# A hybrid decoder step on 8 cores: packed tables and eight row slots in stage one, weights laid out by panel, two sample tokens for eight

## The edit

`DEC`, the number of sample tokens that each core carries, goes from 8 to 2, and so all tiles of 1032 columns become 1026 wide. In stage one the 13 parameter transfers become one from a packed table, and the three loads of low-rank weights one. The ring for rows of `ada_w` has eight slots; rows 4 to 7 take the place of x, two token blocks each, and wait for those blocks to be turned and squared. VectorE normalises the first half of the tokens ahead of the low-rank weights, and takes one low part over from GpSimd. TensorE does the last four rows behind the second spread, and 20 filling matmuls for 10. The weights of keys, values and receptances are stored panel by panel, each partition's 4 KB in one piece. The packing is done on the host in the same way as the other tables. The diff, with some context and three small pieces (a wait's count, two tile sizes) left out:

```diff
@@ -16,7 +16,7 @@
 SEQ = 1024
-DEC = 8
+DEC = 2
 NV = 1 + DEC
@@ -184,12 +184,13 @@
             net.sprev, net.pend, net.step_cols = keep("sprev", [128, DB, DEC]), keep("pend", [128, DB, NCH]), keep("step_cols", [128, DB, 5 * DEC])
+            keep("below_mixed", [128, 640])
             with ExitStack() as mixed:
...
                 with ExitStack() as under:
-                    net.xrow = under.enter_context(nc.sbuf_tensor("x_rows", [128, DB, D], F32))
-                    net.first_ring = under.enter_context(nc.sbuf_tensor("ada0_ring", [128, 4, Ada.GROUP], F32))
+                    net.first_ring = under.enter_context(nc.sbuf_tensor("x_rows", [128, DB, Ada.GROUP], F32))
+                    net.xrow = net.first_ring[:, 0:DB // 2].rearrange("p a (t d) -> p (a t) d", d=D)
                 net.XH, net.XL = (mixed.enter_context(nc.sbuf_tensor(f"hx{n}", [128, DB, 1 + TOK], F32R)) for n in "HL")
@@ -309,31 +310,31 @@
-    def __init__(self, net, ctx, tag, slots=4, strips=1, strip=None, ring=None, acc=None, accT=None):
+    def __init__(self, net, ctx, tag, slots=4, strips=1, strip=None, ring=None, acc=None, accT=None, first=0):
         nc = net.nc
-        self.net, self.slots = net, slots
+        self.net, self.slots, self.first = net, slots, first
         sem = lambda name: net.semaphore(f"{tag}_{name}")
...
         self.accT = ctx.enter_context(nc.psum_tensor(f"{tag}_accT", [128, 4, 128], F32)) if accT is None else accT
-        self.s_w = [sem(f"w{k}") for k in range(slots)]
+        self.s_w = [sem(f"w{k}") for k in range(4)]
         self.s_used, self.s_acc, self.s_strip, self.s_accT, self.s_mod = sem("used"), sem("acc"), sem("strip"), sem("accT"), sem("mod")
...
-        sp.wait_ge(self.s_used, g * DB + k + 1)
+        sp.wait_ge(self.s_used, g * DB + k + 1 + self.slots - len(self.s_w))
         w = self.net.io["ada_w"][layer, k * 128:(k + 1) * 128, column:column + self.GROUP]
-        sp.dma_start(self.ring[:, k % self.slots, :], w).then_inc(self.s_w[k % self.slots], 16)
+        sp.dma_start(self.ring[:, (k + self.first) % self.slots, :], w).then_inc(self.s_w[k % len(self.s_w)], 16)
...
     def row(self, pe, g, k):
-        s = k % self.slots
-        pe.wait_ge(self.s_w[s], g * 16 * (DB // self.slots) + 16 * (k // self.slots + 1))
+        s, n = k % self.slots, len(self.s_w)
+        pe.wait_ge(self.s_w[k % n], g * 16 * (DB // n) + 16 * (k // n + 1))
         for q in range(4):
-            ins = pe.matmul(self.acc[32 * q:32 * q + 32, :], self.net.csil[:, k, :], self.ring[:, s, 512 * q:512 * q + 512], start=(k == 0), stop=(k == DB - 1), tile_position=(0, 32 * q), skip_group_check=True)
+            ins = pe.matmul(self.acc[32 * q:32 * q + 32, :], self.net.csil[:, k, :], self.ring[:, (s + self.first) % self.slots, 512 * q:512 * q + 512], start=(k == 0), stop=(k == DB - 1), tile_position=(0, 32 * q), skip_group_check=True)
         ins.then_inc(self.s_used, 1)
@@ -382,9 +383,9 @@
-def panel_of(w, m):
-
-    return w[:, bass.ds(m, 128)].rearrange("(k p) m -> p k m", p=128)
+def panel_of(panels, p):
+
+    return panels[p].rearrange("p (k m) -> p k m", m=128)
@@ -428,7 +429,7 @@
         wide = ctx.enter_context(nc.psum_tensor("f_wide", [128, NT, 512], F32))
-        ada = Ada(net, ctx, "ada0", ring=net.first_ring, accT=tp[0][:, 0:4, :])
+        ada = Ada(net, ctx, "ada0", slots=DB, ring=net.first_ring, accT=tp[0][:, 0:4, :], first=DB // 2)
         s_const, s_param, s_c, s_xs, s_shift, s_w = sem("const"), sem("param"), sem("c"), sem("xs"), sem("shift"), sem("w")
@@ -454,18 +455,15 @@
             sp.dma_start(crow[1:NV, :], io["c_sample"]).then_inc(s_c, 16)
-            sp.wait_ge(s_zero, 1)
-            for t, table in enumerate(PARAM_TABLES):
-                for name, n in table:
-                    at = PARAM_AT[name] - 128 * t
-                    ap = io[name]
-                    ap = ap.rearrange({1: "(r p) -> r p", 2: "a (r p) -> (a r) p", 3: "a b (r p) -> (a b r) p"}[len(ap.shape)], p=128) if name != "rw_rk" else ap.rearrange("a (b h) d -> (a b) (h d)", h=2)
-                    sp.dma_start(param_rows[at:at + n, t, :], ap).then_inc(s_param, 16)
+            sp.dma_start(param_rows[:], io["param_rows"].rearrange("(t p) x -> p t x", p=128)).then_inc(s_param, 16)
             for k in range(DB):
+                if k >= DB // 2:
+                    t = 2 * (k - DB // 2) + 1
+                    sp.wait_ge(s_tp, turn_of[t] + 1)
+                    sp.wait_ge(s_ss, t + 2)
                 ada.load_row(sp, 0, k, 0, 0)
                 if k == 3:
-                    for name, (at, n, _) in LORA_AT.items():
-                        sp.dma_start(cur[:, :, at:at + n], io[f"rw_{name}1"][0].rearrange("(k p) m -> p k m", p=128)).then_inc(s_w, 16)
+                    sp.dma_start(cur[:], io["lora_first"]).then_inc(s_w, 16)
             sp.wait_ge(s_ss, DB + 1)
@@ -489,11 +487,8 @@
-            for i, x in enumerate((prev, cur)):
-                pool.wait_ge(s_wh, i + 1)
-                if i:
-                    pool.wait_ge(s_wp, 4)
-                pool.tensor_tensor(net.lwL[:, 1 - i], x[:], net.lwH[:, 1 - i].bitcast(F32), ALU.subtract).then_inc(s_wl, 1)
+            pool.wait_ge(s_wh, 1)
+            pool.tensor_tensor(net.lwL[:, 1], prev[:], net.lwH[:, 1].bitcast(F32), ALU.subtract).then_inc(s_wl, 1)
             pool.wait_ge(s_mask, 16)
@@ -507,7 +502,7 @@
                 if what == "param":
-                    pe.wait_ge(s_param, 16 * sum(len(t) for t in PARAM_TABLES))
+                    pe.wait_ge(s_param, 16)
                     for t in range(3):
@@ -551,16 +546,15 @@
                     spread(0)
-                if what in (6, 7):
-                    row(what - 3)
-            row(5)
+                if what == 6:
+                    row(3)
             spread(1)
-            row(6)
-            row(7)
+            for k in range(4, DB):
+                row(k)
             ada.finish(pe, 0)
...
             ada.turn(pe, 0)
-            stay_awake(net, pe, ada.acc[:, 0:128], 10)
+            stay_awake(net, pe, ada.acc[:, 0:128], 20)
             pe.wait_ge(s_freeA, DB)
...
@@ -671,14 +665,13 @@
-            dve.memset(param_rows[:], 0.0).then_inc(s_zero, 1)
             dve.memset(ss[:], 0.0).then_inc(s_zero, 1)
...
             dve.tensor_tensor(crow, crow, csig, ALU.mult).then_inc(s_sil, 1)
-            dve.wait_ge(s_zero, 3)
+            dve.wait_ge(s_zero, 2)
             for what in ("c", "xs", "shift", 0):
@@ -693,20 +686,21 @@
             inverse(0)
-            for t in (5, 6):
+            for t in (5, 6, 7):
                 freed(t)
-            dve.wait_ge(s_w, 48)
+            mean(1)
+            normal(0)
+            inverse(1)
+            dve.wait_ge(s_w, 16)
             for name, (at, n, which) in LORA_AT.items():
...
                 dve.tensor_tensor(prev[:, :, at:at + n], cur[:, :, at:at + n], mix, ALU.mult).then_inc(s_wp, 1)
-            freed(7)
-            mean(1)
             dve.wait_ge(s_wp, 3)
             dve.tensor_tensor(cur[:], cur[:], prev[:], ALU.subtract).then_inc(s_wp, 1)
-            inverse(1)
-            normal(0)
             normal(1)
             dve.tensor_tensor(hx[:, :, 1 + SEQ:1 + TOK], X[:, :, SEQ:TOK], wide[:, 2, 0:DEC].unsqueeze(1).to_broadcast([128, DB, DEC]), ALU.mult).then_inc(s_xn, 1)
+            dve.wait_ge(s_wh, 2)
+            dve.tensor_tensor(net.lwL[:, 0], cur[:], net.lwH[:, 0].bitcast(F32), ALU.subtract).then_inc(s_wl, 1)
             dve.wait_ge(s_sil, 1)
...
@@ -835,7 +831,7 @@
             for p in range(2):
-                sp.dma_start(net.kraw[:, p], panel_of(io["rw_wk"][0], p * 128)).then_inc(s_kraw[p], 16)
+                sp.dma_start(net.kraw[:, p], panel_of(io["rw_panels"], p)).then_inc(s_kraw[p], 16)
             sp.wait_ge(s_oga, DB)
...
@@ -1104,8 +1100,7 @@
         def panel(p):
-            w = io[("rw_wk", "rw_wv", "rw_wr")[p // DB]][0]
-            return panel_of(w, (p % DB) * 128)
+            return panel_of(io["rw_panels"], p)
@@ -3103,8 +3098,7 @@
          ("wkv_prompt", (1, 1, HEADS, HD, HD)), ("wkv_sample", (HEADS, HD, HD)), ("shift_prompt", (1, 1, D)), ("shift_sample", (1, DEC, D))]
-SAME = ("norm1_g", "norm2_g", "ada_w", "ada_b", "rw_mix", "rw_wr", "rw_wk", "rw_wv", "rw_w0", "rw_w1", "rw_w2", "rw_a0", "rw_a1", "rw_a2",
-        "rw_g1", "rw_g2", "rw_kk", "rw_ka", "rw_rk", "rw_lnx_g", "rw_lnx_b", "at_sink")
+SAME = ("ada_w", "rw_w2", "rw_a2", "rw_g2", "at_sink")
@@ -3119,7 +3113,15 @@
     qkv, bias = np.asarray(inputs["at_wqkv"][0]), np.asarray(inputs["at_bqkv"])
-    same["at_bqkv"] = np.ascontiguousarray(np.concatenate([bias[:, order], bias[:, D:]], 1))
+    columns = {"at_bqkv": np.concatenate([bias[:, order], bias[:, D:]], 1)}
+    same["param_rows"] = np.zeros((128 * len(PARAM_TABLES), 128), np.float32)
+    for table in PARAM_TABLES:
+        for name, n in table:
+            a = np.asarray(columns[name] if name in columns else inputs[name])
```

(16 more changed lines are left out.)

## What the kernel has to compute

```python
def ada_params(c, w, b):
    m = jax.nn.silu(c) @ w + b
    ...

def pre_norm(x, g, shift, scale):
    return rms_norm(x, g) * (1 + scale) + shift

def rwkv7_time_mix(h, shift_prev, wkv_prev, mix, w_r, w_k, w_v, w_o, w0, w1, w2,
                   a0, a1, a2, g1, g2, k_k, k_a, r_k, lnx_g, lnx_b):
    prev = jnp.concatenate([shift_prev[:, None, :].astype(h.dtype), h[:, :-1]], axis=1)
    xx = prev - h
    xr, xw, xk, xv, xa, xg = [h + xx * mix[i] for i in range(N_MIX_VEC)]
    r = xr @ w_r
    k = xk @ w_k
    v = xv @ w_v
    w = -jax.nn.softplus(-(w0 + jnp.tanh(xw @ w1) @ w2)) - 0.5
    a = jax.nn.sigmoid(a0 + (xa @ a1) @ a2)
    g = jax.nn.sigmoid(xg @ g1) @ g2
    ...
    state, y = lax.scan(wkv7_step, wkv_prev.astype(f32), xs)
    ...
```

## Where the time went without the edit

| | before |
|---|---|
| time, median of 3 runs | 1120.9 us (1117.53 to 1122.57) |
| time of the profiled execution | 1121.29 us |
| its span, slowest core | 1119.4 us |
| spans of the 8 cores | 1106.0 to 1119.4 us |
| PE busy | 982.1 us (88%) |
| PE weight loads busy | 886.4 us (79%) |
| DVE busy | 627.3 us (56%) |
| ACT busy | 471.4 us (42%) |
| POOL busy | 122.7 us (11%) |
| moved by DMA | 247.51 MB, mean 221 GB/s |
| DMA packets | 166,328, of them 76,128 under 512 B |

### Profiler output for the unedited kernel

The page is one execution under the profiler, slowest core; times in us unless marked ns, Lnnn a source line. Parts: engine busy times, 40 slices in busy tenths (PEclk is TensorE's granted clock), DMA queues, the critical chain, the costliest instruction groups (busy, mean ns, idle before and its releaser), DMA issues.

```text
span 1119.4 us, 24104 instructions; the slowest of 8 cores (1106.0 to 1119.4 us)
## 1 busy us (share of the span) xinstructions
PE 982.1 (88%) x10166; PEld 886.4 (79%) x10166; DVE 627.3 (56%) x1113; ACT 471.4 (42%) x825; POOL 122.7 (11%) x119
## 2 busy tenths in 40 slices
PE   4479899998999977878887789999999998899996
PEld 3267598988899967866567688898888997799996
DVE  3564839788749974236446877565555636221223
ACT  5246967668322333333333446353535434320001
POOL 0351213112122220100002400000000000000000
PEclk9788999999999987999999898999898999988998
DMA  9841688999694998299987388758597423367873
GB/s 291 261 164 71 229 271 218 247 239 257 164 276 110 261 250 230 76 283 309 335 243 250 108 275 279 277 197 300 193 337 261 152 76 114 111 211 263 279 267 114
DMA packets 166328, 247.51 MB, mean 221 GB/s; under 512 B 76128, under 2 KB 125972, under 8 KB 158414
## 3 DMA queue, kind: packets, MB, share of 16 engines
q1 hardware_dynamic: 152476, 196.40, 56.4%
q10 hardware_dynamic: 9250, 27.84, 8.3%
q0 software_dynamic: 4496, 21.74, 5.8%
HBM read 199.80 MB, written 46.40 MB: 220 GB/s over the span
## 4 chain that ended last, share of the span: by engine, by line
PE 44%; DVE 6%; ACT 3%; issue 2%; DMA 1%; POOL 0%; DVEq 0%; ACTq 0%
PE t_acc L2630 14%; PE t_acc L2612 7%; PE t_acc L2613 7%; PE t_acc L2614 7%; PE c_pU L2045 2%; PE c_pG L2045 2%; PE t_aux L336 2%; PE c_pD L2045 2%; DMA c_panels<-in_ada_w 1%; PE c_pA L2045 1%; DVE c_W L2307 1%; ACT c_W L2202 1%; DVE c_S L2292 1%; DVE t_wL L2497 1%; DVE t_rs L2962 0%
## 5 line engine op out<-in xcount | busy, mean ns | idle before, releaser
L1434 PE MATMUL kvr_acc<-hxH,kvr_wH 128*128 128x344 f32 x312 | 103.0, 330 | 4.8 <-ACT kvr_work L1485 2.6
L2490 ACT ACTIVATE t_wH<-c_panels 128x1024 fp32r<-128x1024 f32 x76 | 79.8, 1050 | 52.9 <-PE t_acc L2614 52.9
L1436 PE MATMUL kvr_acc<-hxH,kvr_wL 128*128 128x344 f32 x312 | 99.8, 320 | 0.0
L1435 PE MATMUL kvr_acc<-hxL,kvr_wH 128*128 128x344 f32 x312 | 99.7, 320 | 0.0
L2612 PE MATMUL t_acc<-t_AL,t_wH 128*128 128x258 f32 x320 | 93.1, 291 | 4.1 <-DVE t_AL L2904 2.9
L2497 DVE TENSOR_TENSOR t_wL<-c_panels,t_wH 128x1024 fp32r<-128x1024 f32 x76 | 93.4, 1230 | 0.9 <-ACT t_wH L2490 0.9
L2614 PE MATMUL t_acc<-t_AH,t_wL 128*128 128x258 f32 x320 | 91.7, 286 | 0.0
L2613 PE MATMUL t_acc<-t_AH,t_wH 128*128 128x258 f32 x320 | 91.4, 286 | 0.0
L2612 PE MATMUL t_acc<-t_HL,t_wH 128*128 128x258 f32 x288 | 85.5, 297 | 2.3 <-DVE t_HL L2988 2.3
L2613 PE MATMUL t_acc<-t_HH,t_wH 128*128 128x258 f32 x288 | 84.4, 293 | 0.0
L2614 PE MATMUL t_acc<-t_HH,t_wL 128*128 128x258 f32 x288 | 84.2, 293 | 0.0
(11 more groups left out here) (461 smaller groups left out, 2304.3 us busy)
## 6 DMA issues: line engine op xcount, KB each, us to landing
c_panels<-in_tail_panels SPq DMA_DIRECT2D x78, 1024.0 KB, 6.2
t_ada_ring<-in_ada_w SPq DMA_DIRECT2D x24, 1024.0 KB, 8.7
c_panels<-in_ada_w ACTq DMA_DIRECT2D x16, 1024.0 KB, 12.1
ada_ring<-in_ada_w SPq DMA_DIRECT2D x8, 1024.0 KB, 16.5
scr_BK<-kvr_work SPq DMA_DIRECT2D x32, 256.0 KB, 5.4
hx_saved<-hx SPq DMA_DIRECT2D x8, 516.5 KB, 3.1
kvrb_hx<-hx_saved ACTq DMA_DIRECT2D x8, 516.5 KB, 6.1
scr_A<-lora_oa POOLq DMA_DIRECT2D x8, 516.0 KB, 3.2
```

The source lines that it names most:

```text
L1434: pe.matmul(out, wH[:, s, b, :], net.HH[:, b, t], start=(b == 0), stop=False)
L1435: pe.matmul(out, wH[:, s, b, :], net.HL[:, b, t], start=False, stop=False)
L1436: ins = pe.matmul(out, wL[:, s, b, :], net.HH[:, b, t], start=False, stop=(b == DB - 1))
L2490: act.activation(wH[:, t], ring[:, r, u % 2], ACT.Copy).then_inc(s_whi, 1)
```

## A guess before measuring

The prediction took stage one to end where VectorE's rows and the modulation meet, with serial work behind. 5.5 + 1.8 + 1.6 + 1.5 = 10.4 us off 1120.9 gave about 1110 us, range 1100 to 1118.

## On the chip

Slower: a run takes 8.6% more time than it did.

The changed kernel takes 1216.7 us (median of 4 runs, 1211.51 to 1231.98) against 1121.7 us before (median of 4, 1117.53 to 1124.84). The ratio is 1.0863, 95% interval 1.0819 to 1.0907: it is 8.6% slower. Medians here include a few runs in which one half of the chip was disturbed, while the ratios and the times given for single runs leave these out; as the kernel before itself took 1107.9 to 1127.8 us on the chips used, every ratio is to it on the same chip.

What follows compares the result with a forecast made beforehand.

Steps and rivals of the forecast that it cites:

- narrower rows make the transfers no slower, and save time: Transfers and matmuls with 1026 columns for 1032: 1.8 and 1.6 us off for columns, 1.5 us for shorter pieces and panels.
- shorter pieces and for panels: Stretch with the DMA engines 0.97 busy: shorter pieces elsewhere and panels in one piece for each partition save 1.5 us.
- the 2 and 6 columns fewer in the matmuls: 936 products of 344 columns lose 2, 1.9 ns each, 1.8 us; 192 of 264 lose 6, 8.2 ns each, 1.6 us.
- rows off the 32-byte grid might slow the scratch transfers: Scratch transfers, DMA engines 0.97 busy: rows of 1026 numbers eat the gain, ending at 1124 us; chance of slower 0.06.
- stage one ends 5.5 us earlier: End of stage one: VectorE's normalised rows and the modulation meet near 55.5 us, about 5.5 us earlier.
- the copy of x's block seven: Stage one, VectorE's branch: token block seven is copied at about 36.5 us, the start of the sum to 54.2.
- the steps took what the forecast gave them: VectorE's branch after block seven's copy: halves 8.7, products 2.4, difference and low part 4.6, small steps 2, ending at 54.2 us.
- The modulation's matmuls: Stage one's other branch: about 14 MB of inputs at 257 GB/s, in by 54 us, then 2 us of matmuls and copies.
- what follows is serial and keeps the gain: Everything behind stage one is serial, so the 5.5 us won there count in full in the kernel's time.
- Panels in one piece for each partition: Weight loads where the DMA engines are 0.97 busy: together with shorter pieces elsewhere, they save 1.5 us.

## Review

### Why the prediction was wrong

The forecast was 1110 us, a gain of 10.4; the kernel took 1216.7, a loss of 95.

The main cause of the measured outcome: with two sample tokens the rows of the scratch tensors in HBM are 1026 numbers, 4,104 bytes, laid end to end, so that neighbouring rows share a small unit of HBM (32 bytes fits the runs). Stores of 128 such rows landed one in 7.2 us, piled up behind one another, and so took 23.5 us from issue to landing, where those of 4,128-byte rows took 3.2. With two tokens alone, and nothing else of the change, the kernel took 1228.7 us beside 1127.8; with all of the change but the two tokens the ratio was 1.0003. With rows of the same 4,104 bytes set 64 bytes apart in the tensors of A and L (two of the low-rank results), the stores took 4.0 us and the ratio fell from 1.0863 to 1.0325; with these two written in whole units, 1.0137; with all seven tensors' rows starting on the grid as well, 1.0019 (0.9995 to 1.0044).

Point by point:

- **That narrower rows make the transfers no slower, and save time: wrong, the step that failed.** The sum took 1.5 us off for shorter pieces and for panels, and held no cost for rows off the 32-byte grid. The stores, 0.6% shorter, landed one in 7.2 us, where each had landed in about 3 before; with what waited for them that makes some 95 us lost, where the sum has 1.5 us won. For the 2 and 6 columns fewer in the matmuls the sum took another 3.4 us, worked out as time per column. The product of 342 columns took 331 ns after 330 for 344, and the one of 258 took 364 after 360 for 264. By the median the 2 columns saved 1 ns (319 for 320), where 1.9 were forecast; for the 6 columns the means of the other kernels scatter (352 ns for 264 with all of the change but the two tokens, 353 to 368 for 258 with the stores repaired), so no saving of 8 ns can be seen. Scaling a duration by its width did not give the matmul's time to a few ns, and was wrong altogether for the transfer. And the gain fails without the stores too: with them repaired the ratio was 1.0019 (0.9995 to 1.0044), while the forecast of 1110 us was a ratio of 0.990.
- **That rows off the 32-byte grid might slow the scratch transfers: named as the way to the other side, but sized at 14 us (1124 for 1110) with a chance of 6%.** Measured were some 95 us. It was placed in the stretch from 200 to 250 us, where the DMA engines were 0.97 busy. It struck from 100 to 160 us of the kernel before, where they were 0.50 busy from 100 to 140 and so seemed to have room: 16 stores with two slots each for A and L, for which ScalarE then waited 37.6 us and VectorE 45.6, and neither had before. The last of these stores went out 47.9 us later. What followed them, the store of G (the third low-rank result; 51.5 us for 10.3), and the first loads of the next stage, cost a further 34.8 us: together the 82.7 us by which the next stage's weights came later. Of what lies behind, the end of the scan is 101.6 us later (GpSimd's first fill for the attention stage starts at 737.67 us, for 636.08), and 5.5 us of that come back by the end, which leaves the 96.1 between the spans. G's read, 23.5 us for 13.1, is one of the slower transfers there; the rest was not taken apart.
- **That stage one ends 5.5 us earlier: right in direction, 2.4 us in size** (first scaled row at 59.32, for 61.71). The mis-sized term is the copy of x's block seven, taken at 36.5 from the kernel before. It began at 41.61: the first rows of `ada_w` are now issued from 2.43 us and not from 7.82, and share the DMA engines with x. A block of x landed in 21.0 us, not 12.1; with two tokens alone, and the old order of transfers, it landed in 10.5. From there on the steps took what the forecast gave them, 17.3 us for 17.7. The modulation's matmuls ended at 50.23 + 4.16 = 54.4, near the forecast of about 55, but VectorE was busy to 56.66 + 2.28 = 58.9 with the second half and the low part that it took over.
- **That what follows is serial and keeps the gain:** the first store of A goes out at 106.72 us, for 108.25; with eight tokens 1.8 us of it were still there at the next stage's weights (157.37 us for 159.15). At the end the ratio was 1.0003, with an interval of 0.3% either way, so whether 2 us were kept can't be said.
- **Panels in one piece for each partition:** no gain shows (1.0003 for all of this together), although the kernel sends 24,630 packets fewer (141,698 for 166,328).

On the rules at hand: the Trainium skill, "DMA: Bandwidth & Descriptors", section "Specifications", puts the size below which a DMA engine does a read-modify-write at 512 bytes. The rows of A and L here are 4,104 bytes, above it, and slow all the same when they touch off the grid: in this kernel 0.5 MB of such rows landed in 23.5 us, so the measurement decides. The Trainium skill, "DMA: Bandwidth & Descriptors", section "How a descriptor splits into AXI transactions", says that a read which does not start on a 256-byte boundary costs more. The rows of 4,128 bytes start off that boundary too (4,128 = 16 x 256 + 32), and their stores landed in 3.2 us, so this boundary does not explain the loss here.

What stays open: how the touching rows hold each other up, and how large the shared unit is. Rows 24 bytes apart landed in 6.0 us and rows 64 bytes apart in 4.0, on two chips. A shared unit of 64 bytes would fit these two, but not the kernel before: its rows of 4,128 bytes, laid end to end, meet inside a 64-byte unit at every second edge (4,128 = 64 x 64 + 32), and landed in 3.2 us. Open too is how much the eight cores, which all store at once, add to it (the very first of these stores landed in 4.6 to 10.8 us on the eight cores, and in 3.1 to 3.2 before), and whether the queues of SyncE and ScalarE would be as slow with touching rows: the two tensors go out on GpSimd's queue, and the store of G, on SyncE's, has pieces that lie 3,072 bytes apart. With A and L whole, G's store still took 24.7 us off the grid and 9.9 in whole units. It has 1,024 pieces and so eight times as many edges as a store of A, and their packets took 0.13 us on average for 0.05, again with the same median (0.047 us); why was not found.

### What to carry to other kernels

Before a size is changed, look at the row length in bytes of every tensor that is written to HBM and read back: here rows laid end to end were fast at a multiple of 32 bytes (4,128) and slow at 4,104. Where the width is odd, give the tensor a padded row length and let the store write the padding too. Time for a column or a byte, multiplied with a small difference of width, is not a saving until a row of the profile shows it. A DMA share near 1 at a low rate of bytes (here 1.05 at 102 GB/s) means slow packets, and a stretch with a low DMA share is not safe from them when a short ring of slots waits for each store.

### What the runs showed of the hardware that was not expected

Time from issue to landing of a store of 128 rows from SBUF to HBM, 0.5 MB, all on the same queue: the first store of A on the slowest core, and the median of the eight.

| bytes in a row | distance of rows in HBM | first, us | median, us |
|---|---|---|---|
| 4,128 | 4,128 (before) | 3.2 | 3.2 |
| 4,128 | 4,128 (two tokens, padded) | 3.2 | 3.1 |
| 4,104 | 4,168 | 3.2 | 4.0 |
| 4,104 | 4,128 | 4.6 | 6.0 |
| 4,104 | 4,104 (changed kernel) | 8.3 | 23.5 |

The median of the last line is mostly a wait behind earlier stores, of which up to four are on their way at once; they landed one in 7.2 us. And the cost is not spread over the rows: of 2,048 packets about half took the usual 0.16 to 0.18 us and a quarter over 1 us. The store of hx, with rows of 4,108 bytes that lie 32,864 bytes apart, took 3.3 us in the same kernel: an odd length and an odd start alone did no harm there. Reading the rows of L back was hardly slower (7.9 us for 7.7), but reading G in pieces of 1,032 bytes was (23.5 us for 13.1).
